# Shorter expert routing, and half of the first expert pair's products placed between the pieces of the first gather

## The edit

Routing: the first two counting calls become one over 64 columns, and the count goes to a bank of its own behind the ranks. On VectorE the low half of the second token tile is split off between the two router tiles, two products become one, and the weights are computed behind the first masks. First quad: `gate_up` of pair 0 is cut, two feature tiles after gather piece 1, two after piece 2, the other four where it stood. Pair 0's second and third `chunk` use banks 4 and 5. TensorE and ScalarE read the turns after the first group.

```diff
-            nc.tensor.matmul(o[:, 0:NE], tri[:], sel32[:, 0, :], start=True, stop=True)
-            nc.tensor.matmul(o[:, NE:2 * NE], tri[:], sel32[:, 1, :], start=True, stop=False)
-            nc.tensor.matmul(o[:, NE:2 * NE], ones[:], sel32[:, 0, :], start=False, stop=True)
-            nc.tensor.matmul(o[:, 2 * NE:3 * NE], ones[:], sel32[:, 0, :], start=True, stop=False)
-            nc.tensor.matmul(o[:, 2 * NE:3 * NE], ones[:], sel32[:, 1, :], start=False, stop=True)\
-                .then_inc(*full("cum", 0))
+            nc.tensor.matmul(o[:, 0:2 * NE], tri[:], sel32.rearrange("p m e -> p (m e)"), start=True, stop=False)
+            nc.tensor.matmul(o[:, NE:2 * NE], ones[:], sel32[:, 0, :], start=False, stop=True).then_inc(*full("cum", 0))
+            o = free("count", 0)
+            nc.tensor.matmul(o[:, 0:NE], ones[:], sel32[:, 0, :], start=True, stop=False)
+            nc.tensor.matmul(o[:, 0:NE], ones[:], sel32[:, 1, :], start=False, stop=True).then_inc(*full("count", 0))
...
-            def gate_up(it, i):
+            def gate_up(it, i, k0=0, k1=KT):
                 if i >= 2:
                     pe.wait_ge(S["hid_ready"], it * PAIRS + (i - 1))
                 if i % 2 == 0:
-                    pe.wait_ge(S["chunk_read"], (it * 2 + i // 2) * 6 + 4)
+                    pe.wait_ge(S["chunk_read"], (it * 2 + i // 2) * 6 + k1 // 2)
                 o = ps[i % 2]
-                for k in range(KT):
+                for k in range(k0, k1):
...
             for c in range(4):
                 gather(ps[4 + c], 0, c)
+                if c in (1, 2):
+                    gate_up(0, 0, 2 * (c - 1), 2 * c)
...
-            pe.wait_ge(S["turns_ready"], 1)
-            middle = pe.value_load(turns_[0:1, 0:1], min_val=NG - 2, max_val=NG * ROUNDS - 2)
...
-                    gate_up(it, i)
+                    if (first, i) == (0, 1):
+                        pe.wait_ge(*drained("count", 0))
+                    gate_up(it, i, 4 if (first, i) == (0, 0) else 0)
                     if more:
                         chunk(it, j, c)
...
+                    apart = (first, i) == (0, 0)
                     if more:
-                        chunk(it, j, c + 1)
+                        chunk(it, j, c + 1, ps[4] if apart else None)
...
                     if more:
-                        chunk(it, j, c + 2)
+                        chunk(it, j, c + 2, ps[5] if apart else None)
 
             group(0, 0, False)
+            pe.wait_ge(S["turns_ready"], 1)
+            middle = pe.value_load(turns_[0:1, 0:1], min_val=NG - 2, max_val=NG * ROUNDS - 2)
...
-            split_tokens(0)
...
+            split_tokens(0)
             for m in range(TT):
                 dve.wait_ge(*filled("rt", m))
                 V.tensor_scalar(lg2[:, m, :], bank("rt", m)[:, 0:NG + NE], rstd[:, m:m + 1], None, ALU.mult)\
                     .then_inc(*read("rt", m))
+                if m == 0:
+                    split_tokens(1)
...
-            for m in range(TT):
-                step(V.tensor_tensor(rmul[:, m, :, :], lg2[:, m, NG:NG + NE].rearrange("p (g e) -> p g e", g=NG),
-                                     fgs[:, m, :].unsqueeze(2).broadcast_to([P, NG, EG]), ALU.mult))
-            settle()
+            link(V.tensor_tensor(rmul[:], lg2[:, :, NG:NG + NE].rearrange("p m (g e) -> p m g e", g=NG),
+                                 fgs[:].unsqueeze(3).broadcast_to([P, TT, NG, EG]), ALU.mult))
...
-            V.tensor_tensor(e2, top2, top1, ALU.subtract).then_inc(S["e2_ready"], 1)
             link(V.tensor_tensor(rig[:], f1, f2, ALU.add))
             V.tensor_tensor(sel32.rearrange("p m (g e) -> p m g e", g=NG),
...
-            split_tokens(1)
+            V.tensor_tensor(e2, top2, top1, ALU.subtract).then_inc(S["e2_ready"], 1)
+            dve.wait_ge(*filled("cum", 0))
...
+            slots_of(0, 0)
             dve.wait_ge(S["gexp_ready"], TT)
             dve.wait_ge(S["e2exp_ready"], 1)
             link(stt(w0, e2, 1.0, gsum, ALU.add, ALU.mult))
...
             slots_of(1, 4)
-            dve.wait_ge(*drained("cum", 0))
+            dve.wait_ge(*filled("count", 0))
+            V.tensor_reduce(count[:, 0:1], bank("count", 0)[:, 0:NE], AX.X, ALU.max).then_inc(*read("count", 0))
+            dve.wait_ge(*drained("count", 0))
```

More of the change, by code:

```diff
@@ L120, in bank_plan @@
     order += [("x3T", t) for t in range(KT)]
-    order += [None] * ((6 - len(order)) % 8) + [("rt", 0), ("rt", 1), ("cum", 0)]
+    order += [None] * ((6 - len(order)) % 8) + [("rt", 0), ("rt", 1), ("cum", 0), ("count", 0)]
     second = plan_from(order, uses)
@@ L965, in slots_T, with chunk @@
                 last.then_inc(S["chunk_full"], 1)
-            def chunk(it, j, c):
+            def chunk(it, j, c, o=None):
                 q1 = it * 2 + (j + 1)
-                pe.wait_ge(S["chunk_read"], q1 * 6 + c)
+                pe.wait_ge(S["chunk_read"], q1 * 6 + (c if o is None else 0))
                 if c == 0:
@@ L973, in chunk @@
                     pe.wait_ge(S["wslot_ready"], q1 * 2 + (1 if c else 0))
+                o = ps[7] if o is None else o
                 if c < 4:
-                    gather(ps[7], (j + 1) % 2, c)
+                    gather(o, (j + 1) % 2, c)
                 else:
-                    slots_T(ps[7], (j + 1) % 2, c - 4)
-            def gate_up(it, i):
+                    slots_T(o, (j + 1) % 2, c - 4)
+            def gate_up(it, i, k0=0, k1=KT):
                 if i >= 2:
@@ L1448, in _ @@
                 copy_chunk(0, -1, c, ps[4 + c] if c < 4 else ps[c - 2])
-            act.wait_ge(S["turns_ready"], 1)
-            middle = act.value_load(turns_[0:1, 0:1], min_val=NG - 2, max_val=NG * ROUNDS - 2)
             def group(it, first, is_last):
@@ L1461, in group @@
                         copy_hidden_T(it, i - 1)
+                    apart = (first, i) == (0, 0)
                     if more:
-                        copy_chunk(it, j, c + 1)
+                        copy_chunk(it, j, c + 1, ps[4] if apart else None)
                     if old:
@@ L1466, in group @@
                     if more:
-                        copy_chunk(it, j, c + 2)
+                        copy_chunk(it, j, c + 2, ps[5] if apart else None)
             group(0, 0, False)
+            act.wait_ge(S["turns_ready"], 1)
+            middle = act.value_load(turns_[0:1, 0:1], min_val=NG - 2, max_val=NG * ROUNDS - 2)
             with act.Fori(0, middle) as it:
@@ L2056, in _ @@
                     .then_inc(*read("rt", m))
+                if m == 0:
+                    split_tokens(1)
             for m in range(TT):
                 dve.wait_ge(*drained("rt", m))
+            link(V.tensor_reduce(top1, lg2[:, :, 0:NG], AX.X, ALU.max))
             V.tensor_reduce(ngmax, lg2[:, :, 0:NG], AX.X, ALU.max, negate=True).then_inc(S["gmax_ready"], 1)
-            link(V.tensor_reduce(top1, lg2[:, :, 0:NG], AX.X, ALU.max))
             first_max(fgs[:], lg2[:, :, 0:NG], top1, NG)
-            for m in range(TT):
-                step(V.tensor_tensor(rmul[:, m, :, :], lg2[:, m, NG:NG + NE].rearrange("p (g e) -> p g e", g=NG),
-                                     fgs[:, m, :].unsqueeze(2).broadcast_to([P, NG, EG]), ALU.mult))
-            settle()
+            link(V.tensor_tensor(rmul[:], lg2[:, :, NG:NG + NE].rearrange("p m (g e) -> p m g e", g=NG),
+                                 fgs[:].unsqueeze(3).broadcast_to([P, TT, NG, EG]), ALU.mult))
             link(V.tensor_reduce(rig[:], rmul[:].rearrange("p m g e -> p m e g"), AX.X, ALU.add))
@@ L2101, in _ @@
             slots_of(0, 0)
-            V.tensor_reduce(count[:, 0:1], o[:, 2 * NE:3 * NE], AX.X, ALU.max).then_inc(*read("cum", 0))
+            dve.wait_ge(S["gexp_ready"], TT)
+            dve.wait_ge(S["e2exp_ready"], 1)
+            link(stt(w0, e2, 1.0, gsum, ALU.add, ALU.mult))
+            link(V.reciprocal(w0, w0))
+            link(V.tensor_tensor(f2, f2, spread(e2, EG), ALU.mult))
+            link(V.tensor_tensor(f1, f1, f2, ALU.add))
+            V.tensor_tensor(IW[:, :, P:136], f1, spread(w0, EG), ALU.mult).then_inc(S["weights_ready"], 1)
             slots_of(1, 4)
-            dve.wait_ge(*drained("cum", 0))
+            dve.wait_ge(*filled("count", 0))
+            V.tensor_reduce(count[:, 0:1], bank("count", 0)[:, 0:NE], AX.X, ALU.max).then_inc(*read("count", 0))
+            dve.wait_ge(*drained("count", 0))
             link(V.tensor_tensor(over[:, 3:6], over[:, 0:3], count[:, 0:1].broadcast_to([P, 3]), ALU.is_lt))
```

## The computation

```python
def hierarchical_moe(h, w_group, w_router, w_gate, w_up, w_down):
    group_logits = einsum('td,dg->tg', h, w_group)            # 4 groups
    group_prob = softmax(group_logits); g_sel = argmax(group_logits)
    p_group = group_prob[g_sel]
    expert_logits = einsum('td,de->te', h, w_router)          # 32 experts
    in_prob = softmax(expert_logits of group g_sel)           # 8 of them
    top_p, top_i = top_k(in_prob, 2); top_p = top_p / sum(top_p)
    combine = one_hot(g_sel) * p_group * (one_hot(top_i) * top_p).sum()
    for grp in range(4):
        hid = silu(h @ w_gate[grp]) * (h @ w_up[grp]) * combine[:, grp]
        y = y + hid @ w_down[grp]                             # 1024 -> 256 -> 1024
    return y
```

## The kernel as it stood

| what | value |
|---|---|
| median of the timed runs | 997.47 us |
| the profiled execution's own time | 998.34 us |
| its span in the trace | 996.6 us |
| TensorE busy | 936.8 us (94%) |
| VectorE, ScalarE busy | 502.2 us (50%), 308.1 us (31%) |
| share of the chain that ended last: TensorE, VectorE, ScalarE, DMA | 74%, 18%, 5%, 2% |
| mean granted TensorE clock | 0.978 |
| TensorE busy from 760 us to 996 us | 226.65 of 236 us |
| DMA from 760 us to 996 us | 0.88 busy, 359 GB/s |

### Profiler output for the unedited kernel

How to read it: one execution, slowest core, us unless ns; L and a number is a source line. 1 busy time by engine, 2 the same in 40 slices (tenths; PEclk the granted TensorE clock), 3 DMA queues, 4 the chain that set the end, 5 groups by cost and what they waited for, 6 DMA issues and landing times.

```text
span 996.6 us, 12855 instructions
## 1 busy us (share of the span) xinstructions
PE 936.8 (94%) x4986; PEld 645.2 (65%) x4986; DVE 502.2 (50%) x1048; ACT 308.1 (31%) x578; POOL 84.4 (8%) x140
## 2 busy tenths in 40 slices
PE   4999999999997999999879999989978999999996
PEld 3784468867855999999768875765454445445442
DVE  6599999447226656555443535541331333333334
ACT  4412111423013445444341241352332222222213
POOL 5701210000000122000000001000000000000000
PEclk9999999999999999999979999999979999999999
DMA  9622444241424456445502425220338999999971
GB/s 360 258 85 85 169 168 169 87 167 31 181 84 169 169 194 254 186 168 179 205 39 95 159 85 211 86 85 1 131 146 342 416 388 418 406 397 418 395 296 63
DMA packets 22498, 197.98 MB, mean 199 GB/s; under 512 B 2752, under 2 KB 2880, under 8 KB 4656
## 3 DMA queue, kind: packets, MB, share of 16 engines
q1 hardware_dynamic: 16128, 157.45, 40.5%
q0 software_dynamic: 6000, 38.72, 9.9%
q10 hardware_dynamic: 320, 1.11, 0.3%
HBM read 196.22 MB, written 1.05 MB: 198 GB/s over the span
## 4 chain that ended last, share of the span: by engine, by line
PE 74%; DVE 18%; ACT 5%; DMA 2%; issue 1%; ACTq 0%; DVEq 0%
PE bank L441 14%; PE bank L990 11%; PE bank L621 6%; PE bank L622 6%; PE bank L623 6%; PE bank L1014 5%; PE bank L954 4%; PE bank L449 3%; PE bank L808 3%; PE bank L1028 3%; DVE state_region L1646 2%; PE bank L754 1%; PE bank L794 1%; DVE state_region L1624 1%; PE bank L801 1%; DVE conv_region L1504 1%
## 5 line engine op out<-in xcount | busy, mean ns | idle before, releaser
L441 PE MATMUL bank<-hT,weight_ring 128*128 128x256 f32 (+1 forms) x768 | 172.8, 387 | 2.2 <-DMA weight_ring<-in_stream 2.2
L441 PEld LDWEIGHTS bank<-hT,weight_ring 128*128 128x128 f32 x768 | 146.9, 192 | 27.1 <-DMA weight_ring<-in_stream 2.3
L621 PE MATMUL bank<-split 128*128 128x256 f32 (+1 forms) x384 | 124.0, 323 | 7.6 <-DVE split L1755 6.6
L622 PE MATMUL bank<-split 128*128 128x256 f32 (+1 forms) x384 | 123.8, 322 | 0.0
L623 PE MATMUL bank<-split 128*128 128x256 f32 (+1 forms) x384 | 123.6, 322 | 0.0
L990 PE MATMUL bank<-weight_ring,gate_region 128*64 128x512 f32 x512 | 114.0, 598 | 0.0
L1755 DVE TENSOR_TENSOR split<-weight_ring,split 128x1024 fp32r<-128x1024 f32 x64 | 75.5, 1221 | 34.4 <-ACT split L1259 28.4
L621 PEld LDWEIGHTS bank<-split 128*128 128x128 f32 x384 | 74.2, 193 | 13.7 <-issue 8.4
L990 PEld LDWEIGHTS bank<-weight_ring,gate_region 128*64 128x64 f32 x512 | 35.5, 138 | 67.0 <-issue 65.0
L623 PEld LDWEIGHTS bank<-split 128*128 128x128 f32 x384 | 74.3, 194 | 5.3
L622 PEld LDWEIGHTS bank<-split 128*128 128x128 f32 x384 | 74.3, 193 | 5.0
(11 more groups left out here) (458 smaller groups left out, 1298.3 us busy)
## 6 DMA issues: line engine op xcount, KB each, us to landing
weight_ring<-in_stream SPq DMA_DIRECT2D x42, 2048.0 KB, 7.9
weight_ring<-in_experts_gu SPq DMA_DIRECT2D x64, 1024.0 KB, 8.8
state_region<-in_experts_dn POOLq DMA_DIRECT2D x32, 1024.0 KB, 8.0
state_region<-in_ln_g POOLq DMA_DIRECT2D x3, 512.0 KB, 4.8
state_region<-in_ln_b POOLq DMA_DIRECT2D x3, 512.0 KB, 5.7
tokA<-in_x ACTq DMA_DIRECT2D x2, 512.0 KB, 4.9
conv_region<-in_b_in POOLq DMA_DIRECT2D x1, 1024.0 KB, 11.2
out<-tokB SPq DMA_DIRECT2D x2, 512.0 KB, 2.7
```

The source lines that it names most:

```text
L441: last = nc.tensor.matmul(o, w[:, k, c0:c0 + P], xT[:, k, n0:n1], start=(k == 0), stop=(k == nk - 1))
L621: nc.tensor.matmul(o, l(HI), r(HI), start=start, stop=False)
L622: nc.tensor.matmul(o, l(HI), r(LO), start=False, stop=False)
```

## A guess before measuring

The prediction saw one chain from router products through VectorE's choice, counting and slot masks to TensorE, busy nearly throughout behind it. Gains of 1.4 + 1.8 + 0.2 + 1.3 - 0.5 = 4.2 us gave 993.2 us, range 991.6 to 995.4.

## Timing with the edit

The edit saved 0.54% of the run time.

| | before | after |
|---|---|---|
| median of the timed runs | 997.77 us | 993.97 us |
| ratio to before, 95% interval | | 0.9946 (0.9924 to 0.9969) |
| the profiled execution's own time | 998.34 us | 994.27 us |
| its span in the trace | 996.6 us | 992.6 us |
| TensorE busy | 936.8 us | 935.1 us |

Both medians are of five runs, with two more of the kernel before than its 997.47 us at the time of the prediction.

A forecast was written before the change was run, and what follows sets the result against it.

The forecast's parts named there:

- every gain to reach the end whole: Behind the routing chain TensorE is busy nearly throughout, so whatever the chain gains before it should reach the end whole.
- Routing gives the gather a start 1.4 us sooner: Before the first gather: ranks wait for two counting calls, not five, 1.3 us; a shorter VectorE chain gives 0.1.
- Two waits for ScalarE's copy go, 1.8 us: Three gathers behind the first pair share one bank; TensorE waits twice about 0.9 us; two other banks end that.
- The clock's second fall goes with the waits, 1.3 us: The granted clock's fall to 0.50 from 750.7 follows the stretch with the two waits; expected to go, 1.3 us gained.
- The prediction's 1.94 us for that gather: Behind the second fall of the clock, a gather was said to take 1.94 instead of 1.2 us.
- its 7.09 us for the pair: Behind the second fall of the clock, the pair's products were said to take 7.67 instead of 7.09 us.
- A wait of 0.2 us ahead of the first pair goes: A little wait ahead of the first pair's products was expected to end, giving 0.2 us.
- Laying the first pair's products among the gather's pieces loses 0.5 us: Gate and up products now stand in the first slow stretch, up to 737.0; about 0.5 us lost.
- The prediction's reason: In the first slow stretch each gate or up product loses more than a gather's, which lost some 1.3 of 6.13 us.
- their two terms: The banks' terms behind the first pair: 1.8 us for the two waits and 1.3 us for the clock's second fall.

## Looking back

### Why the prediction was right, and where a step failed

The kernel went from 997.77 to 993.97 us, 3.8 less; forecast were 4.2 less (993.2 us, range 991.6 to 995.4), and the direction held. The main cause is the banks: the three gathers behind the first pair of experts no longer share one accumulation bank. With that alone, in the kernel before, the time was 994.40 us (ratio 0.9956, 0.9931 to 0.9982), and the trace's stretch from the first rank product to the end of the second pair's products was 27.67 us, just as with the whole change, against 31.58 before. In that stretch the prediction took every gain to reach the end whole, and here it failed: the shorter routing kept about half of what it gained, and the interleaving lost more than was set down. Term by term:

- *Routing gives the gather a start 1.4 us sooner.* Right: from the router's last product to the gather it took 7.77 us before and 6.36 after; the two rank calls took 1.08 us where five calls had taken 2.36. But only about half of it lasts. The granted clock of TensorE fell to 0.50 while the router's products still ran and came back 13.6 us later, at 737.0 us before and at 736.9 in the changed kernel: the end of the slow stretch did not move with the gather. The clock rose 4.6 us behind the gather's start before, 5.8 behind it in the changed kernel and 6.0 with the pair in one piece, so the sooner start was spent on products at the low clock. The routing was worth 0.7 us in the traces from the first rank product on (27.67 us with the banks alone, 26.99 with banks and routing) and 0.14 us ahead of it, 0.8 in all. The prediction had no term for this.
- *Two waits for ScalarE's copy go, 1.8 us.* Right and a little short: the waits were twice 0.93 us, and 24 gather products in a row also take 0.5 us less than three groups of eight apart.
- *The clock's second fall goes with the waits, 1.3 us.* Right, and 0.2 small: the third gather took 2.08 us at 0.50 and 1.21 at full clock, the second pair 7.67 and 7.02, together 1.5. The prediction's 1.94 us for that gather was TensorE's busy time in a window that cut the gather off, and its 7.09 us for the pair was the first pair's. With useless products put into the waits, and the waits left in place, the clock stayed at 1.00 and the kernel was 1.25 us faster (0.9979, 0.9959 to 0.9998). In the trace of the whole change with all three gathers in one bank again, the fall was back.
- *A wait of 0.2 us ahead of the first pair goes.* Wrong: the weight load for the last four tiles of the first pair still stands idle 0.20 us for ScalarE's last copy (at 742.83 us), as the one for the whole pair did before (at 739.45 us). Only the pieces ahead of these tiles moved.
- *Laying the first pair's products among the gather's pieces loses 0.5 us.* This is the term that was mis-sized. From the start of the gather to the end of the first pair's products the changed kernel took 15.41 us against 14.15, so 1.26 were lost. About 0.5 is the clock that stays low 1.2 us longer (a microsecond at the low clock loses some 0.44 here: 14.15 us against 32 x 0.128 + 0.93 + 7.09 = 12.1 at full clock, over 4.6 us), a cost of the sooner start. The interleaving's own part is 0.67: with the pair in one piece the kernel took 993.14 us against 993.97, and 26.99 us in the trace against 27.67. The prediction's reason was that gate and up products lose more at the low clock than a gather's. That was wrong in the main. It took eight gather products at full clock to need 1.2 us, as they do standing alone, when in a row they take 1.02, so the gather's own loss at the low clock was underrated (about 2.0 us, not 1.3). Eight gate and up products that ran into the rise took 2.89 us, 2.0 of them at the low clock, against 1.87: a loss of some 0.5 for each microsecond, so the prediction's reason is worth about 0.1 us (an estimate from these figures). What mostly costs is the handover between the two kinds of product. In a kernel with four extra products ahead of the ranking, whose clock was up by then, the pair's products cut in three took 7.39 us against 7.09 in one piece, and a gather piece alone 1.15 against 1.02, together 0.56 of the 0.67. That split is worked out from pieces; no run changed the handovers alone. The interval of the timed runs is wider than the 0.67, so it rests on the traces.

The errors nearly cancel: 1.4 + 2.4 + 1.5 - 1.3 is 4.0 where 1.4 + 1.8 + 0.2 + 1.3 - 0.5 had been set down. That the sum came so close is in part luck: the banks gave 0.8 us more than their two terms, and the low clock and the interleaving took 0.8 more than theirs.

The Trainium skill, TensorE: Matmul & The Clock Gate, section A second HAM failure mode: psum-queue depth-cycling, tells of another kernel, one that cycles through accumulation banks: TensorE is idle for very short times between groups of products, and often enough that the clock swings between its two levels. This case's traces agree that short pauses suffice: two of 0.93 us had 0.50 behind them, and filled or removed they did not.

What stays open: with the rest of the change and all three gathers in one bank again, the profiled execution took 998.36 us, as the kernel before (998.34), but the median of the timed runs was 996.16, and its interval (0.9952 to 1.0004) doesn't decide whether routing and interleaving bring nothing or some 2 us by themselves. At a like mean clock these runs are 0 to 0.7 us below those of the kernel before, and the traces of the banks alone and of the whole change differ by 0.14 us; both speak for well under 2 us. Why a handover costs 0.1 us, and what sets where the clock rises, is open too.

### What to carry to other kernels

Look first for the place where one engine waits for another to drain a single bank, and count what lies behind it, not only the wait: here 1.86 us of waits were worth 3.9, since they also cost TensorE its clock and its unbroken row of products. Where TensorE has no idle time, cutting its work into pieces and laying them among one another gave nothing here and cost about 0.1 us for each handover. A head start inside a stretch at the low clock buys work at the low clock, if the end of the stretch does not move with it: here about half of 1.4 us lasted. So look at where that stretch begins and ends before such a gain is added up.

### What the runs showed of the hardware

- More work made the kernel faster: 12 products without use, 1.8 us of them, inside two waits of 0.93 us, kept the granted clock at 1.00 and took 1.25 us off the timed median and 1.37 us off the stretch in the trace.
- The rise of the clock did not follow the start of the dense work: it came 4.6 us behind the first gather product in the kernel before, and 5.8 to 6.0 us behind it in the changed kernel and in the one with the pair in one piece, whose gathers start 1.3 us sooner against the ranking.
- The clock fell at 723.4 us in the kernel before while TensorE was busy with the router's products (128x36, fp32) for 1.57 of 1.60 us; they had begun at 720.3 us, behind a wait of 1.2 us.
- Four extra products (128x256, fp32) ahead of the ranking did not settle it: in one kernel the clock rose at about 727 us and fell again between 730 and 732, in another, the same up to there, it stayed at 0.50 from 724.3 to 738.0. The Trainium skill, TensorE: Matmul & The Clock Gate, section What's actually happening, says that the number of products a kernel runs before its clock rises differs from run to run ("it's run-variable"), and these two traces agree.
- Eight gather products take 1.02 us within a row of 24 and 1.15 when other products stand on both sides, both at full clock.
